# Expert loop: fp32r down projection in three products, GpSimd sharing the low parts, ScalarE staging the indices

**Profile.** How to read it: one execution, slowest core, us unless ns; L and a number is a source line. 1 busy time by engine, 2 the same in 40 slices (tenths; PEclk the granted TensorE clock), 3 DMA queues, 4 the chain that set the end, 5 groups by cost and what they waited for, 6 DMA issues and landing times.

```text
span 2650.6 us, 33228 instructions
## 1 busy us (share of the span) xinstructions
PE 2439.5 (92%) x9808; PEld 1676.3 (63%) x9808; DVE 1652.6 (62%) x2265; ACT 1068.9 (40%) x1460; POOL 685.8 (26%) x744
## 2 busy tenths in 40 slices
PE   2899998988799996999489999999999999999998
PEld 2787776644366664454257676767676767676765
DVE  7214446588723322336367777777777777787776
ACT  4113333478701110110044545454545454545453
POOL 1000000067600100112723333333333333333332
PEclk9998887989999998998789999999999999999999
DMA  7020000100133324211379987899988756765565
GB/s 256 21 68 24 24 24 24 52 1 1 30 118 96 111 76 147 99 48 37 123 222 273 265 229 214 224 305 314 259 246 241 196 145 160 210 152 115 131 181 137
DMA packets 244475, 371.13 MB, mean 140 GB/s; under 512 B 22144, under 2 KB 190080, under 8 KB 236736
## 3 DMA queue, kind: packets, MB, share of 16 engines
q1 hardware_dynamic: 205552, 269.82, 30.4%
q0 software_dynamic: 38864, 100.52, 19.0%
HBM read 542.04 MB, written 77.79 MB: 234 GB/s over the span
## 4 chain that ended last, share of the span: by engine, by line
PE 80%; ACT 6%; DVE 6%; POOL 3%; issue 3%; DMA 2%; SPq 0%; POOLq 0%; DVEq 0%; ACTq 0%
PE ps L605 74%; PE ps L803 4%; ACT tmp L877 3%; POOL slot_table L1709 3%; ACT region L877 1%; PE ps L820 1%; DMA region<-in_w_ada 1%; DVE tmp L1160 1%; DVE gate_parts L1395 1%; DMA region<-in_w_out 1%; DVE region L1182 0%; ACT L873 0%; PE ps L761 0%; POOL keep_low L1669 0%; DVE sqx L1367 0%
## 5 line engine op out<-in xcount | busy, mean ns | idle before, releaser
L605 PE MATMUL ps<-region 128*128 128x512 f32 (+9 forms) x2600 | 953.1, 544 | 55.6 <-DMA region<-in_w_out 13.9
L605 PEld LDWEIGHTS ps<-region 128*128 128x128 f32 (+2 forms) x2600 | 413.3, 195 | 477.3 <-issue 403.9
L605 PE MATMUL ps<-gate_up_parts,rows_high 128*128 128x512 f32 x2032 | 680.4, 416 | 3.0 <-DVE rows_low L1577 3.0
L1586 DVE TENSOR_TENSOR gate_up_parts<-gate_up,gate_up_parts 128x1024 fp32r<-128x1024 f32 x512 | 591.5, 1217 | 1.1 <-ACT gate_up_parts L1084 1.0
L1084 ACT CAST gate_up_parts<-gate_up 128x1024 fp32r<-128x1024 f32 x512 | 498.9, 1056 | 55.1 <-DMA out_rows<-region 38.9
L605 PEld LDWEIGHTS ps<-gate_up_parts,rows_high 128*128 128x128 f32 x2032 | 382.6, 188 | 135.6 <-issue 59.8
L605 PE MATMUL ps<-gate_up_parts,rows_low 128*128 128x512 f32 x1016 | 398.9, 393 | 0.0
L877 ACT ACTIVATE region<-ps 128x256 f32<-128x256 f32 (+2 forms) x179 | 76.4, 429 | 793.2 <-PE ps L605 793.1
L1743 POOL DMA_INDIRECT out_rows<-region,tmp x127 | 230.0, 1811 | 396.5 <-DVE region L1570 298.4
L1570 DVE SCALAR_TENSOR_TENSOR region<-ps,tmp,region 128x512 f32<-128x512 f32 x254 | 190.8, 751 | 176.2 <-PE ps L605 176.2
L605 PEld LDWEIGHTS ps<-gate_up_parts,rows_low 128*128 128x128 f32 x1016 | 191.0, 188 | 42.3
(11 more groups left out here) (242 smaller groups left out, 2578.0 us busy)
## 6 DMA issues: line engine op xcount, KB each, us to landing
gate_up<-in_w_e_gate SPq DMA_DIRECT2D x128, 1024.0 KB
gate_up<-in_w_e_up SPq DMA_DIRECT2D x128, 1024.0 KB
region<-in_w_e_down SPq DMA_DIRECT2D x127, 1024.0 KB
region<-in_w_in SPq DMA_DIRECT2D x36, 512.0 KB, 4.3
region<-in_w_ada SPq DMA_DIRECT2D x64, 256.0 KB, 2.7
region<-in_w_ada SPq DMA_DIRECT2D x4, 2048.0 KB, 16.2
region<-in_x SPq DMA_DIRECT2D x16, 512.0 KB, 15.7
out_rows<-region SPq DMA_DIRECT2D x9, 512.0 KB, 2.6
```

Of the source, the lines that this page charges most:

```text
L605: return pe.matmul(o, l, r, start=start, stop=stop, skip_group_check=skip)
L1586: dve.tensor_tensor(gu_lo[b][:, ks, :], e_gu[b][:, ks, :], gu_hi[b][:, ks, :].bitcast(F32), ALU.subtract).then_inc(w_lo, 1)
```

**Timings so far.**

| | before |
|---|---|
| time, median of 3 runs | 2654.12 us (2652.31 to 2654.81) |
| profiled execution, its time and span | 2652.53 us, 2650.6 us |
| busy, share of the span | PE 92%, VectorE 62%, ScalarE 40%, GpSimd 26% |
| chain that ended last | PE 80%, ScalarE 6%, VectorE 6%, GpSimd 3%, issue 3%, DMA 2% |
| VectorE, scaling half of y, 128x512 from PSUM | 751 ns each, two for a tile |
| VectorE, low half of the rows, 128x512 from PSUM | 687 ns each, two for a tile |
| VectorE, product and copy of 128x256 | 410 and 425 ns, one each for a tile |
| ScalarE, high part of gate and up, 128x1024 | 1056 ns each, four for a tile |
| GpSimd, gather and scatter of a tile | 1058 and 1811 ns |

**Task.**

```python
rows = h_pad[tok]
y = swiglu(rows, w_gate[e], w_up[e], w_down[e])      # (silu(h @ w_gate) * (h @ w_up)) @ w_down
return acc.at[tok].add((y * w[:, None].astype(y.dtype)).astype(acc.dtype)), None
# D_MODEL 1024, EXPERT_DIM 256, N_EXPERTS 64, TOP_K 8; tokens sorted by expert into slots
```

**Change tried.** The down projection takes fp32r operands: for each half of the output and each of two slices of the contraction there are three products instead of one float32 product. ScalarE copies the transposed activations out of PSUM as the high part, and VectorE makes the low part. ScalarE makes the high parts of the down weights (two copies of 128x1024), VectorE the low part of one half and GpSimd of the other. ScalarE also writes the indices for gather and scatter, which GpSimd wrote before. Several operations are joined in pairs: gate and up parts (four of 128x1024 to two of 128x2048, on each engine), the parts of the rows, and the scaling of y. TensorE now transposes the activations of tile i ahead of gate and up of tile i+1, and VectorE scales tile i at the head of its next round. The load of down weights waits for both low parts of the tile that used the buffer, no longer for its products.

```diff
+        down_high = [over(f"down_high{b}", A, 2048) for b, A in enumerate((A_VI + 4096, A_HG + 8192))]
+        down_low = [over(f"down_low{b}", A, 2048) for b, A in enumerate((A_VI + 6144, A_W + 2048))]
+        act_high, act_low = over("act_high", A_HT + 5120, 4 * P), over("act_low", A_HT + 5632, 4 * P)
...
-                    sp.wait_ge(y_ps, read)
+                    sp.wait_ge(dn_lo[0], read)
+                    sp.wait_ge(dn_lo[1], read)
...
-                load_gate_up(2 + b, b, 4 * (b + 1))
+                load_gate_up(2 + b, b, 2 * (b + 1))
             with sp.Fori(0, NTILES // 2 - 1) as pair:
                 i = 2 * pair
...
             def gate_up(i, b):
 
-                pe.wait_ge(xt_lo, 2 * i + 2)
-                pe.wait_ge(w_lo, 4 * i + 4)
+                pe.wait_ge(xt_lo, i + 1)
+                o = ps[2 + b].rearrange("p (u n) -> p u n", u=2)
                 for k in range(KD):
-                    o = ps[2 + b][:, :]
-                    mm(o, xg_hi[b][:, k, :], gu_hi[b][:, k, :], k == 0, False)
-                    mm(o, xg_hi[b][:, k, :], gu_lo[b][:, k, :], False, False)
-                    last = mm(o, xg_lo[b][:, k, :], gu_hi[b][:, k, :], False, k == KD - 1)
+                    if k % (KD // 2) == 0:
+                        pe.wait_ge(w_lo, 2 * i + (2 * k // KD + 1))
+                    mm(o, xg_hi[b][:, k, :], gu_hi[b][:, :, k, :], k == 0, False)
+                    mm(o, xg_hi[b][:, k, :], gu_lo[b][:, :, k, :], False, False)
+                    last = mm(o, xg_lo[b][:, k, :], gu_hi[b][:, :, k, :], False, k == KD - 1)
                 last.then_inc(gu_ps, 1)
 
             def turn_act(i, b):
...
                 last.then_inc(at_ps, 1)
 
             def down(i, b, y_before):
-                pe.wait_ge(at_sb, i + 1)
-                pe.wait_ge(ew_in[b][2], (i - b) * 8 + 16)
+                pe.wait_ge(at_lo, i + 1)
+                pe.wait_ge(dn_lo[0], i + 1)
+                pe.wait_ge(dn_lo[1], i + 1)
+                if y_before is not None:
+                    pe.wait_ge(y_sb, y_before)
                 for half in range(2):
-                    if y_before is not None:
-                        pe.wait_ge(y_sb, y_before + (half + 1))
-                    for k in range(2):
-                        last = mm(ps[5 + half][:, :], e_aT[b][:, k, :], e_d[b][:, k, BANK * half:BANK * half + BANK],
-                                  k == 0, k == 1)
-                    last.then_inc(y_ps, 1)
+                    o, cols = ps[5 + half], slice(BANK * half, BANK * half + BANK)
+                    for kk in range(2):
+                        mm(o, aT_hi[b][:, kk, :], d_hi[b][:, kk, cols], kk == 0, False)
+                        mm(o, aT_hi[b][:, kk, :], d_lo[b][:, kk, cols], False, False)
+                        last = mm(o, aT_lo[b][:, kk, :], d_hi[b][:, kk, cols], False, kk == 1)
+                last.then_inc(y_ps, 1)
 
             wait_emptied(pe, len(jobs) - 1)
             turn_rows(0, 0, True)
             gate_up(0, 0)
             turn_rows(1, 1)
 
-            gate_up(1, 1)
-            turn_act(0, 0)
-            turn_rows(2, 0)
-            down(0, 0, None)
-            gate_up(2, 0)
-            turn_act(1, 1)
-            turn_rows(3, 1)
-            down(1, 1, 0)
...
             with pe.Fori(1, NTILES // 2) as pair:
                 i = 2 * pair
                 for b in range(2):
+                    turn_act(i + b, b)
                     gate_up(i + (b + 1), 1 - b)
-                    turn_act(i + b, b)
                     turn_rows(i + (b + 2), b)
-                    down(i + b, b, 2 * i + (2 * b - 2))
+                    down(i + b, b, i + b)
             turn_act(NTILES - 1, 0)
-            down(NTILES - 1, 0, 2 * NTILES - 4)
+            down(NTILES - 1, 0, NTILES - 1)
 
...
-            def move_xT(i, b, reuse):
-
-                if reuse:
-                    act.wait_ge(gu_ps, i - 1)
-                for kh in range(2):
-                    act.wait_ge(xt_ps, 2 * i + (kh + 1))
-                    act.copy(xg_hi[b][:, 4 * kh:4 * kh + 4, :],
-                             ps[kh][:, :].rearrange("p (k t) -> p k t", k=4)).then_inc(xt_hi, 1)
+            def move_xT(i, b):
+
+                act.wait_ge(xt_ps, 2 * i + 2)
+                act.copy(xg_hi[b], rows_ps).then_inc(xt_hi, 1)
 
             def weights_hi(i, b, reuse):
 
...
                     act.wait_ge(gu_ps, i - 1)
                 for part_no in range(2):
                     act.wait_ge(ew_in[b][part_no], (i - b) * 8 + 16)
-                for q in range(4):
-                    act.copy(gu_hi[b][:, 2 * q:2 * q + 2, :], e_gu[b][:, 2 * q:2 * q + 2, :]).then_inc(w_hi, 1)
-
-
+                for q in range(2):
+                    ks = slice(KD // 2 * q, KD // 2 * (q + 1))
+                    act.copy(gu_hi[b][:, :, ks, :], e_gu[b][:, :, ks, :]).then_inc(w_hi, 1)
+
+            def move_aT(i, b, reuse):
+
+                act.wait_ge(at_ps, i + 1)
+                if reuse:
+                    act.wait_ge(y_ps, i - 1)
+                act.copy(aT_hi[b], aT_ps).then_inc(at_hi, 1)
+
+            def down_hi(i, b, reuse):
+
+                act.wait_ge(ew_in[b][2], (i - b) * 8 + 16)
+                if reuse:
+                    act.wait_ge(y_ps, i - 1)
+                for kk in range(2):
+                    act.copy(d_hi[b][:, 1 - kk, :], e_d[b][:, 1 - kk, :]).then_inc(dn_hi, 1)
+
+            def gather_index(i, b):
+                act.copy(gat_idx[b], tab[:, bass.ds(i, 1), 0]).then_inc(gat_ready, 1)
+
+            def scatter_index(i, b, reuse):
+
+                if reuse:
+                    act.wait_ge(y_out[b], (i - b) * 8)
+                act.copy(sca_idx[b], tab[:, bass.ds(i, 1), 0]).then_inc(sca_ready, 1)
+
+            act.wait_ge(tab_in, 16)
+            act.wait_ge(tabi_ready, 1)
+            for b in range(2):
+                gather_index(b, b)
...
+            with act.Fori(1, NTILES // 2 - 1) as pair:
                 i = 2 * pair
                 for b in range(2):
+                    move_aT(i + b, b, True)
                     weights_hi(i + (b + 2), b, True)
+                    down_hi(i + (b + 1), 1 - b, True)
                     silu(i + (b + 1), 1 - b, True)
-                    move_xT(i + (b + 2), b, True)
+                    move_xT(i + (b + 2), b)
+                    gather_index(i + (b + 4), b)
+                    scatter_index(i + b, b, True)
...
                     dve.wait_ge(at_ps, i - 1)
                 dve.tensor_tensor(e_a[b], e_s[b], ps[2 + b][:, FE:2 * FE], ALU.mult).then_inc(act_sb, 1)
 
-            def move_aT(i, b, reuse):
-                dve.wait_ge(at_ps, i + 1)
+            def aT_low(i, b, reuse):
+                dve.wait_ge(at_hi, i + 1)
                 if reuse:
-                    dve.wait_ge(y_ps, 2 * i - 2)
-                dve.tensor_copy(e_aT[b], ps[4][:, 0:2 * P].rearrange("p (k t) -> p k t", k=2)).then_inc(at_sb, 1)
+                    dve.wait_ge(y_ps, i - 1)
+                dve.tensor_tensor(aT_lo[b], aT_ps, aT_hi[b].bitcast(F32), ALU.subtract).then_inc(at_lo, 1)
+
+            def down_low(i, b, reuse):
+                dve.wait_ge(dn_hi, 2 * i + 2)
+                if reuse:
+                    dve.wait_ge(y_ps, i - 1)
+                dve.tensor_tensor(d_lo[b][:, 0, :], e_d[b][:, 0, :], d_hi[b][:, 0, :].bitcast(F32), ALU.subtract
+                                  ).then_inc(dn_lo[0], 1)
 
             def scale_y(i, b, gate, reuse):
 
+                dve.wait_ge(y_ps, i + 1)
                 if reuse:
                     dve.wait_ge(y_out[b], (i - b) * 8)
-                for half in range(2):
-                    dve.wait_ge(y_ps, 2 * i + (half + 1))
-                    sl = slice(BANK * half, BANK * half + BANK)
-                    dve.scalar_tensor_tensor(e_y[b][:, sl], ps[5 + half][:, :], gate, gate2b[:, sl],
-                                             ALU.mult, ALU.mult).then_inc(y_sb, 1)
+                dve.scalar_tensor_tensor(e_y[b], y_pair, gate, gate2b, ALU.mult, ALU.mult).then_inc(y_sb, 1)
 
             def rows_lo(i, b):
 
-                for kh in range(2):
-                    dve.wait_ge(xt_hi, 2 * i + (kh + 1))
-                    dve.tensor_tensor(xg_lo[b][:, 4 * kh:4 * kh + 4, :],
-                                      ps[kh][:, :].rearrange("p (k t) -> p k t", k=4),
-                                      xg_hi[b][:, 4 * kh:4 * kh + 4, :].bitcast(F32), ALU.subtract
-                                      ).then_inc(xt_lo, 1)
+                dve.wait_ge(xt_hi, i + 1)
+                dve.tensor_tensor(xg_lo[b], rows_ps, xg_hi[b].bitcast(F32), ALU.subtract).then_inc(xt_lo, 1)
 
             def weights_lo(i, b):
-                for q in range(4):
-                    dve.wait_ge(w_hi, 4 * i + (q + 1))
-                    ks = slice(2 * q, 2 * q + 2)
-                    dve.tensor_tensor(gu_lo[b][:, ks, :], e_gu[b][:, ks, :], gu_hi[b][:, ks, :].bitcast(F32),
```

(165 more changed lines are left out.)

**Predicted.** TensorE was taken to set the pace of the expert loop, before and after. 2654 - 89 (cheaper down products) + 9 (waits) + 5 (transfers) gave about 2579 us, range 2556 to 2618.

**After the run.** Change in run time: -1.6%.

| | before | after |
|---|---|---|
| median time | 2653.35 us (4 runs) | 2610.52 us (4 runs, 2607.81 to 2612.09) |
| ratio to before | | 0.9837, 95% interval 0.9820 to 0.9854 |
| span of the profiled execution | 2650.6 us | 2609.6 us |

The kernel became 43 us faster. The forecast was 2579 us, a gain of 75 us: the time lies inside the range, but a good two fifths of the gain did not come.

What follows compares the result with a forecast made beforehand.

Steps and rivals of the forecast that it cites:

- GpSimd's subtraction: Expert loop, GpSimd: one subtraction of 2.5 us on top of 3.4 us a tile, not needed for most of a tile.
- TensorE's saving: Expert loop, down projection: 3.44 us becomes 2.74 us, removing 0.70 us a tile (9.5 us a tile), 89 us in all.
- VectorE's load: Expert loop, VectorE: 8.1 us a tile plus 1.2 us, less about 0.4 us, giving 8.9 to 9.1 of 9.5 us.
- term for waits: Expert loop: with VectorE this full, 0.05 to 0.1 us a tile allowed for waits, 9 us in the sum.
- Transfers: Expert loop, DMA already at full share with 309 GB/s; a 7% faster loop would ask for 330; 5 us taken back.
- The other side: Expert loop: VectorE keeps 2.1 us idle a tile and paces at 11.1 us, about 2768 us; chance of slower 0.05.

**Why the prediction was right in direction and range, and where its sum missed.**

The main cause of the outcome: TensorE's cheaper products make the kernel 82 us faster, and GpSimd's subtraction for the down weights takes 40 us of it back, because it makes VectorE wait while both read SBUF, and VectorE has become the pacing engine. With that subtraction cut to 8 columns the kernel took 2570.96 us instead of 2610.52 (and 2653.35 before).

**TensorE's saving** (forecast: 0.70 us a tile, 10.2 to 9.5 us, 89 us in all): borne out, and a little more. With GpSimd's subtraction cut to 8 columns a tile takes 9.35 us in the stretch with fewer transfers (10.16 before), a saving of 0.81 us or 103 us in all. Over 1190 us of the loop a tile takes 9.52 us (5748 matmul records, 46 a tile, are 125 tiles) and took 10.17 before. Eight float32 pieces 0.43 us apart gave way to twelve fp32r products 0.23 us apart. That kernel gained 82 us, where the forecast, net of waits and transfers, was 75. The joined operations and the new order on TensorE belong to the same change, and no run took them apart from the products.

**VectorE's load** (forecast: 8.9 to 9.1 us of 9.5, and 0.05 to 0.1 us a tile for waits): the step that failed, in its term for waits. Its own work is even less, 1083 us for 125 tiles, or 8.66 us, as measured with GpSimd's subtraction cut: the joined operations gave back 0.6 us and not 0.4 (8.06 before, plus 1.22 for the new subtraction, less 8.66). But in the kernel after it is busy for 1162 us in 121 tiles, 9.6 us of 9.8. The difference of 0.9 us, put at 0.05 to 0.1, is waiting for GpSimd. Its down subtraction takes 2042 ns and not 1224, and the two pieces of gate and up 2367 ns each and not 2285: 0.82 + 2 x 0.08 = 0.98 us a tile. VectorE had 9.52 - 8.66 = 0.86 us of idle time to hide it in, less what its waits for others need, and 9.83 - 9.52 = 0.31 us a tile came out: 127 x 0.31 = 39 us, the 40 that came back when the subtraction was cut.

**GpSimd's subtraction** (forecast: one of 2.5 us, not needed for most of a tile, so free): right as to its size, 2.49 us, and as to its consumer, since TensorE waited for it for 5.5 us in the whole loop:

```profile
PE ps L613 <- POOL down_low L1810: 5.5, 7, 1.3
```

What was left out is that it has a price for another engine while it runs. The trace shows the turns: where GpSimd came first, VectorE's subtraction of two SBUF operands was held until it ended (1.89 us for 1.2); where VectorE came first, GpSimd needed 3.50 us for 2.42. An operation of VectorE with one input in PSUM ran beside it at 1.28 us, as without it. The kernel before had such a subtraction on GpSimd too, in its attention part. Most of VectorE's operations beside it read PSUM. The timelines of GpSimd and of VectorE in the kernel before:

```profile
700.75 2.38 POOL L1669 TENSOR_TENSOR keep_low<-region,keep_high 128x1024 fp32r<-128x1024 f32 x1
```
```profile
701.12 1.22 DVE L1490 TENSOR_TENSOR region<-region,ps 128x1024 f32<-128x1024 f32 x1 [0.42 <-PE ps L605]
702.26 1.22 DVE L1226 SCALAR_TENSOR_TENSOR region<-ps,tmp 128x1024 f32<-128x1024 f32 x1
```

They kept their 1.22 us. But the price was there to be read too, on a short VectorE operation with both inputs in SBUF. Its timeline, beside GpSimd's subtraction and, 11 us later, without it:

```profile
684.51 1.17 DVE L1230 TENSOR_TENSOR region<-region,before 128x256 f32<-128x256 f32 x1
...
695.42 0.43 DVE L1230 TENSOR_TENSOR region<-region,before 128x256 f32<-128x256 f32 x1
```
```profile
682.74 2.65 POOL L1669 TENSOR_TENSOR keep_low<-region,keep_high 128x1024 fp32r<-128x1024 f32 x1
```

It took 1.17 us for 0.43 and ended 0.29 us after GpSimd's subtraction. So the trace of the kernel before showed both the size and the price, and the prediction took only the size from it. The Trainium skill states the rule in "SBUF — State Buffer", section "Who interferes with whom": a VectorE instruction with two SBUF inputs contends with a GpSimd instruction that reads SBUF, not with one that only writes it. Both halves agree with the runs here: 2042 ns beside the subtraction, 1216 ns when GpSimd subtracted 8 columns alone and filled the rest with zeros for 1.80 us a tile (2576.40 us in all).

**Transfers** (forecast: 5 us, beside 9 for waits): with the waits somewhat larger than forecast by themselves, and large through the collision. With the subtraction cut, the loop's 9.52 us a tile lie 0.17 above the 9.35 of the stretch with fewer transfers, 21 us in all for transfers and waits together; no run parts the two. In the stretch with the most transfers the kernel after needed 10.8 us a tile, more than the 10.1 of before. Scatters follow one another, each waits for the one before to land, and GpSimd's queue behind them is late; its subtraction then met VectorE's pair on gate and up, which took 6.67 us for 4.48. With the loads of the expert weights cut to a quarter this stretch ran at 9.6 us a tile and the kernel took 2585.24 us. With all its loads and GpSimd's subtraction cut to 8 columns it ran at 9.7 us a tile.

**The sum, put right:** 103 us saved at TensorE (forecast 89), less 21 for waits and transfers (forecast 14), less 40 for GpSimd's subtraction (forecast nothing), are 42 us; measured were 43. That the time fell inside the range owes something to luck: no term or rival of the forecast leads to its upper end, 2618 us, and the larger saving at TensorE made up for part of it.

**The other side** (named rival: VectorE keeps 2.1 us of idle time a tile and paces at 11.1 us): it did become the pacing engine, but not by idle time. Its idle time shrank from 247 to 28 us of the 1190 in the loop; the time went into waits that its records count as busy.

That the help of GpSimd was worth little is shown by the kernel in which VectorE makes both halves of the low part and GpSimd none: 2620.56 us. The hand-over of half of the work gained 10 us, where a help that cost nothing would have gained about 50 (2620.56 - 2570.96).

**What to carry to other kernels.**

Before work goes to GpSimd, look at what VectorE does at that time: a VectorE operation with two SBUF inputs waited here for the rest of a reading GpSimd operation, though the trace shows neither idle time nor a wait. Look for such a pair in the trace of the kernel before, and compare the mean duration of one form with its duration alone; the same form at 2.04 and 1.22 us is a wait in disguise. Here VectorE was left with 0.86 us of slack in 9.52, or 9%, and waits of 0.98 us a tile used it up; a queue that ran late under heavy transfers made them hit longer operations.

**What the runs showed of the hardware.**

- The record of a VectorE operation that waits for GpSimd counts the wait as busy: 1.89 us in place of 1.2, with no idle time shown before it.
- The turns are exclusive: in 109 of 109 tiles in which VectorE's subtraction began while GpSimd's ran, it ended 1.08 to 1.10 us after it. They go by order of arrival in nearly all tiles: a GpSimd subtraction that came second to a piece of gate and up took 3.50 us in place of 2.42.
- In two of 121 tiles VectorE's record begins first, by 0.55 and 0.32 us, and VectorE still waited for the whole of GpSimd's subtraction. In both a gather was running on GpSimd when VectorE's record began. Why the order was turned there is open: other subtractions of VectorE that began beside a gather took 1.21 to 1.25 us. The two engines' timelines at the first place, GpSimd's first:

```profile
1479.90 1.04 POOL L1791 DMA_INDIRECT region<-h_rows,tmp  x1 [0.30 <-issue]
1480.97 2.41 POOL L1810 TENSOR_TENSOR down_low<-region,down_high 128x1024 fp32r<-128x1024 f32 x1
```
```profile
1480.42 4.05 DVE L1619 TENSOR_TENSOR down_low<-region,down_high 128x1024 fp32r<-128x1024 f32 x1
```

- GpSimd needs 2.42 us for a subtraction of 128x1024 that VectorE does in 1.22 us. Where they took turns its help spared VectorE almost nothing: 0.98 us of waiting a tile, against 2282 - 1224 = 1058 ns for doing that half itself.
